# Norms fed into another stream's stages: roots spread by a split into bf16 rows, norm steps at points of their own, and half of some squares on VectorE

## The chip, the cores and the metric

The kernel is one program on the 8 cores of one Trainium2 chip. Each core handles one of 8 prompt sequences (2048 positions) and 16 of 128 sample sequences of 8 positions (128 columns), with its own copy of the weights' stream from HBM; the cores exchange nothing. The metric is device microseconds of the slowest core for one execution.

## What is computed

A step of two trunk layers and a final norm. Cut to what matters here (rmsnorm scales each position by the root of its mean square over the model dimension of 1024):

```python
for l in range(DEPTH):                       # DEPTH = 2
    sh1, sc1, g1, sh2, sc2, g2 = split(silu(c) @ w_ada[l] + b_ada[l])
    h = rmsnorm(x, norm_mix[l]) * (1 + sc1) + sh1
    if l % 2 == 0:                           # pooling groups | short gated conv
        a, xin, bg, cg = split(h @ w_in0)
        mix = concat(pool_mixer(a), bg * causal_dwconv(cg * xin)) @ w_out0
    else:                                    # spatial gating in chunks of 128 positions
        u, v = split(gelu(h @ w_uv1))
        mix = (u * spatial_gating(rmsnorm(v, g_v1), w_s1, b_s1)) @ w_out1
    x = x + g1 * mix
    h = rmsnorm(x, norm_ffn[l]) * (1 + sc2) + sh2
    ga, va = split(causal_dwconv(h @ ffn_up[l]))
    x = x + g2 * ((gelu(ga) * va) @ ffn_down[l])      # D_FF = 2816
y = rmsnorm(x, norm_final)
```

The dimensions: model 1024, pooling 512, short conv 512, gate 1024. The samples have the same weights with states of their own. Outputs are y of both groups and the states' last rows. Matmuls are bf16 with sums in fp32.

## The kernel before

**Streams and stages.** A core cuts its sequence into stream A (the first 1024 positions and the 128 sample columns; the residual xa and xs_t, the normed input ha) and stream B (the second 1024 positions; xb, hb). All lie transposed: the model dimension in 8 blocks on partitions, positions in the free direction. The stages run in the order m0A, m0B, f0A, f0B, m1A, m1B, f1A, f1B: the mixer of layer 0 for A, then for B, the ConvFFN of layer 0 for A and B, and the same for layer 1 (m1A and m1B are the spatial gating). An opening and an ending stand around them. Each engine has a program written out by hand, and the order of its instructions is fixed by these stage functions (mixer0, mixer1, ffn).

**Norms beside the other stream.** While TensorE works on one stream, the norm that the other stream needs for its next stage is laid between its work. A stage's function calls feed() at fixed points (NFEED[s] times in stage s), on each engine at the same points, and FEED[s], made by feed_table (L52), says which norm steps and which pieces of the conditioning matmul (w_ada, "ada") each call issues. The steps of one norm:

- ("sq", ti, k): ScalarE squares two blocks of the residual (128x512 each) into ha or hb, for half ti of the stream; "sqs" the sample's columns.
- "sums": TensorE multiplies 128 columns of squares with a column of ones, 8 blocks for each of 8 or 9 groups of columns (64 or 72 matmuls of 128x1), into a single PSUM bank. VectorE adds eps and puts them into rs (root_in, L1394), GpSimd raises them to the power -0.5 (root, L1874, tensor_tensor with pow), in rs_t [128, 9], fp32.
- "bcast": TensorE spreads the roots over all partitions: eight matmuls of a column of rs_t broadcast to 128x128 with an fp32 identity (spread, L715), into a pair of PSUM banks, and for stream A a ninth into a single bank.
- "rcopy": ScalarE copies the pair to rstd. "aps0" and "aps1" are the sample's products.
- ("ap", ti, k): VectorE multiplies two blocks of the residual with a scale from mod and with rstd, into bg, and ScalarE adds the shift and writes ha or hb. In f1B, ("fin", ti, k) is the same for the final norm of stream A.

Before, a stage's steps stand in one list, with None as a gap, and feed_table spreads the list evenly over the calls.

**Around them.** An FFN stage runs over 22 blocks j of 128 channels of both halves of the up-projection. In a block TensorE makes up(j, 1), a unit where there is one, and up(j, 0). A unit (unit_at, L64) is a quarter of the output columns of a down-projection: blocks j = 1 to 4 hold the four that the previous stage left, 9 to 12 and 16 to 19 (f1B: 16 and 17) those of this one. A unit's result is added to the residual by VectorE (unit_main; xb<-pp,mod,xb). Feeding calls are in units' blocks from j = 4 on, up to three per block. For each half of a block ScalarE evicts the pair to E and makes Y (scale and bias), VectorE adds two taps of the width-3 conv (Y<-E,par_t,Y), and later ScalarE's gelu and VectorE's product (R<-Y) follow. In m0A and m0B, groups P (pooling) and then, for each i of 0 to 3, x, c and b (short conv) follow each other, with a feed after each; VectorE makes the pooling's sliding sums (Y<-Y), the product E<-pp,E and two taps. In m1A and m1B, eight blocks of u and v go first; v is normed by a path of its own (rv, L1700 and L2093; v_norm makes R<-Y,rv,R).

**What limits buffers.** TensorE writes main results to pairs of banks (pp, a ring of three) and small ones to single banks (ps, a ring of two), each given out in program order by class Plan. Weights come by GpSimd's queue into seven slots, each requested when the last user of the slot is done. So an engine that falls behind holds up TensorE through a pair that isn't freed, and GpSimd's requests through a slot.

Line 671 is the helper gemm of TensorE, 1062 ScalarE's activation, 1389 VectorE's scalar_tensor_tensor, 1392 its tensor_tensor, 1397 root_in, 1866 GpSimd's weight request.

Of the kernel before, what the change touches and what calls it, by code (L numbers as in the profile page):

```python
# [12 lines left out]
D = 1024  # L13
# [29 lines left out]
NFEED = {"m0A": 39, "m0B": 33, "f0A": 33, "f0B": 33, "m1A": 39, "m1B": 37, "f1A": 33, "f1B": 25}

ADA_AT = {"m0A": (0, 8, (26, 27, 28, 29, 30, 31, 32, 33, 35, 36)), "m0B": (0, 18, (1, 6, 18, 19, 22, 27)),
          "f0A": (1, 0, (1, 3, 6, 9, 19, 20, 21, 22, 23, 25, 27, 30)), "f0B": (1, 12, (1, 5, 9, 18, 19, 21, 25, 29)),
          "m1A": (1, 20, (1, 10, 22, 29))}


def feed_table(s):  # L50

    steps, calls = NORM_STEPS[s], NFEED[s]  # L52
    layer, first, points = ADA_AT.get(s, (0, 0, ()))
    out, done = [], 0
    for c in range(1, calls + 1):
        upto = min(len(steps), -(-len(steps) * c * 20 // (17 * calls)))
        out.append(([x for x in steps[done:upto] if x is not None],
                    [(layer, first + i) for i, p in enumerate(points) if p == c]))
        done = upto
    return out  # L60
# [73 lines left out]
def make_plan():  # L134
# [104 lines left out]
    def ffn(s, samp):  # L239
        f = Feed(s)  # L240
        for j in range(22):
# [20 lines left out]
            if u is not None:  # L262
# [89 lines left out]
def build_program():  # L352
# [59 lines left out]
    ones_bf = sb("ones_bf", [128, 128], BF16)  # L412
# [38 lines left out]
    consts, id_made, sc_made = sem("consts"), sem("id_made"), sem("sc_made")  # L451
    sq_made, rs_made, bw_made, ha_made, hd_made, hs_made, as_made = (
# [115 lines left out]
    HFROM = {"m0B": "m0A", "f0A": "m0B", "f0B": "f0A", "m1A": "f0B", "m1B": "m1A", "f1A": "m1B", "f1B": "f1A"}  # L568
    FI = {s: i for i, s in enumerate(FFN)}
# [97 lines left out]
    def pe_program(e):  # L667
# [49 lines left out]

        def ada(l, p):
# [6 lines left out]
        def feed(s, f):  # L725
            steps, pieces = f.next()
            st = NST[s]
            for x in steps:
                if x == "sums":
# [3 lines left out]
                    e.wait_ge(sq_made, SQ0[s] + (17 if st == 0 else 16))  # L733
# [130 lines left out]
        def ffn(s, st):  # L864
# [11 lines left out]
            for j in range(22):  # L876
# [183 lines left out]
    def act_program(e):  # L1060
# [40 lines left out]

        def h_done(s):

            p = {"m0B": ("b", "m0A", 3), "f0A": ("b", "m0B", 3), "f0B": ("up", "f0A", 21, 0), "m1A": ("up", "f0B", 21, 0),
                 "m1B": ("u", "m1A", 7), "f1A": ("u", "m1B", 7), "f1B": ("up", "f1A", 21, 0)}[s]
            return full_of("ps", p) if s == "m1B" else full_of("pp", p)
# [111 lines left out]
        def ffn(s, st):  # L1218
# [38 lines left out]
            def up(j, c):  # L1257
# [1165 lines left out]
```

## Time and profile before

| | us |
|---|---|
| median of 3 runs | 1528.03 |
| lowest and highest run | 1527.17, 1633.7 |
| profiled execution, its own time | 1526.68 |
| its span, first to last instruction, slowest core (1) | 1525.1 |
| other cores' spans | 1515.7 to 1523.8 |
| TensorE busy on core 1 | 1428.4 (94%) |
| VectorE, ScalarE, GpSimd busy | 1037.2, 799.7, 339.4 |

The profile is of one execution on its slowest core. Times in the rows are from the start of its span. The span and the own time differ by 1.6 us that lie before the first and after the last instruction. The mean granted clock of TensorE was 0.980 on core 1, and 0.981 as the median of either half of the cores. An instruction's duration and the distance between two starts differ on TensorE, where matmuls are pipelined: distances between starts are what counts.

### The profile page before, as it was taken

The numbers are of one execution on the slowest core, as the hardware profiler recorded it, in microseconds if no ns is written. First come the engines' busy times: TensorE is split into PE (matmuls) and PEld (weight loads), VectorE is DVE, ScalarE is ACT, GpSimd is POOL, SyncE is SP. The second block draws the span as 40 slices with busy tenths as digits, with TensorE's granted clock in tenths as the row PEclk, the third lists the DMA queues.
The fourth block names the chain that finished last, engine by engine and source line by source line (L and its number), as shares of the span: only waits on it lengthen the run. The fifth ranks groups of instructions, "written<-read, shape, count | busy, mean of one in ns | idle before, by whom it ended". The sixth has DMA issues, their size and how long they took to land.

```text
span 1525.1 us, 27114 instructions; the slowest of 8 cores (1515.7 to 1525.1 us)
## 1 busy us (share of the span) xinstructions
PE 1428.4 (94%) x9294; PEld 749.6 (49%) x9294; DVE 1037.2 (68%) x1061; ACT 799.7 (52%) x978; POOL 339.4 (22%) x773
## 2 busy tenths in 40 slices
PE   1777997999999999999998999999999999999996
PEld 1444553455555544454456666545555544444444
DVE  1665566667679777758855533666858977867886
ACT  3354155557466546645545515546737764655453
POOL 2211121223233212222213002112223131212120
PEclk9998999999999999999999999999999999999998
DMA  9939638555559545546634733445444444445523
GB/s 213 214 92 165 102 65 139 102 101 105 91 90 164 102 68 97 86 81 106 105 70 70 140 53 61 74 83 95 81 81 80 86 77 73 79 70 126 137 44 111
DMA packets 62251, 151.71 MB, mean 99 GB/s; under 512 B 12962, under 2 KB 27938, under 8 KB 61604
## 3 DMA queue, kind: packets, MB, share of 16 engines
q0 software_dynamic: 33984, 120.34, 47.7%
q1 hardware_dynamic: 28132, 29.64, 6.3%
q8 instruction: 76, 1.25, 0.3%
q14 instruction: 59, 0.48, 0.1%
HBM read 252.42 MB, written 17.85 MB: 177 GB/s over the span
## 4 chain that ended last, share of the span: by engine, by line
PE 78%; DVE 7%; DMA 6%; ACT 4%; issue 4%; POOL 0%; DVEq 0%; ACTq 0%; SPq 0%; POOLq 0%
PE pp L671 72%; PE ps L671 6%; DMA wsl<-w_ada 4%; DVE Y L1389 3%; ACT Y L1062 2%; DVE R L1392 1%; ACT E L1062 1%; DVE Y L1392 1%; DMA xa<-xp 1%; ACT hb L1062 1%; DMA R<-stp 1%; ACT ha L1062 1%; DVE ha L1389 1%; DVE xb L1389 0%; DMA yp<-ha 0%
## 5 line engine op out<-in xcount | busy, mean ns | idle before, releaser
L1389 DVE SCALAR_TENSOR_TENSOR Y<-E,par_t,Y 128x1184 f32<-128x1184 f32 (+1 forms) x368 | 502.0, 1366 | 232.7 <-ACT Y L1062 177.4
L671 PE MATMUL pp<-ha,wsl 128*128 128x512 bf16 (+1 forms) x1840 | 427.5, 383 | 1.8 <-DVE xa L1389 1.0
L671 PE MATMUL pp<-R,wsl 128*128 128x512 bf16 (+2 forms) x1928 | 421.6, 375 | 0.6 <-DVE xb L1389 0.6
L671 PE MATMUL pp<-hb,wsl 128*128 128x512 bf16 x1792 | 405.1, 385 | 12.5 <-DVE xb L1389 8.0
L1062 ACT ACTIVATE E<-pp 128x1024 f32<-128x1024 f32 x192 | 196.4, 1023 | 304.7 <-PE pp L671 298.5
L671 PEld LDWEIGHTS pp<-R,wsl 128*128 128x128 bf16 x1928 | 185.2, 98 | 211.4 <-issue 1.1
L671 PEld LDWEIGHTS pp<-hb,wsl 128*128 128x128 bf16 x1792 | 175.9, 99 | 226.6 <-issue 27.2
L1062 ACT ACTIVATE Y<-E,par_t 128x1184 f32<-128x1184 f32 (+1 forms) x184 | 240.6, 1308 | 87.1 <-DVE E L1392 29.7
L671 PEld LDWEIGHTS pp<-ha,wsl 128*128 128x128 bf16 x1840 | 176.4, 99 | 193.7 <-issue 14.0
L1870 POOL COPY cffn<-E 128x2 f32<-128x2 f32 x176 | 92.5, 526 | 435.7 <-ACT E L1062 435.7
L1392 DVE TENSOR_TENSOR R<-Y 128x1184 bf16<-128x1184 f32 (+1 forms) x86 | 112.2, 1304 | 6.2 <-ACT Y L1062 5.3
L1062 ACT ACTIVATE Y<-Y 128x1184 f32<-128x1184 f32 (+1 forms) x88 | 97.9, 1112 | 17.3 <-DVE Y L1389 17.2
L1389 DVE SCALAR_TENSOR_TENSOR xa<-pp,mod,xa 128x1024 f32<-128x1024 f32 x64 | 79.8, 1278 | 31.7 <-PE pp L671 31.7
L1389 DVE SCALAR_TENSOR_TENSOR xb<-pp,mod,xb 128x1024 f32<-128x1024 f32 (+3 forms) x80 | 83.3, 1065 | 23.9 <-PE pp L671 23.9
L1062 ACT ACTIVATE Y<-pp 128x1024 f32<-128x1024 f32 x33 | 33.5, 1015 | 100.1 <-PE pp L671 70.3
L1866 POOL DMA_DIRECT2D wsl<-ffn_up x88 | 46.9, 533 | 173.7 <-PE pp L671 82.1
L671 PE MATMUL ps<-ha,wsl 128*128 128x128 bf16 x896 | 69.8, 223 | 2.6 <-DVE ha L1392 2.0
L671 PEld LDWEIGHTS ps<-ha,wsl 128*128 128x128 bf16 x896 | 59.5, 99 | 24.3 <-issue 3.6
L671 PE MATMUL ps<-sc_t,wsl 128*128 128x17 bf16 x768 | 26.9, 172 | 43.8 <-DMA wsl<-w_ada 43.5
L1062 ACT ACTIVATE E<-ps 128x128 f32<-128x128 f32 x92 | 24.4, 265 | 78.9 <-PE ps L671 73.0
L1062 ACT ACTIVATE hb<-xb 128x512 bf16<-128x512 f32 (+2 forms) x88 | 46.6, 581 | 25.5 <-DVE xb L1389 25.5
L671 PEld LDWEIGHTS ps<-sc_t,wsl 128*128 128x128 bf16 x768 | 26.0, 98 | 56.0 <-issue 49.4
(112 smaller groups left out, 998.1 us busy)
## 6 DMA issues: line engine op xcount, KB each, us to landing
wsl<-ffn_up POOLq DMA_DIRECT2D x88, 512.0 KB, 5.8
wsl<-w_ada POOLq DMA_DIRECT2D x48, 512.0 KB, 8.5
wsl<-ffn_down POOLq DMA_DIRECT2D x32, 448.0 KB, 5.1
wsl<-w_in POOLq DMA_DIRECT2D x16, 512.0 KB, 12.0
wsl<-w_out POOLq DMA_DIRECT2D x16, 512.0 KB, 6.8
wsl<-ffn_down POOLq DMA_DIRECT2D x16, 512.0 KB, 5.4
wsl<-w_uv POOLq DMA_DIRECT2D x16, 512.0 KB, 6.2
o_ffn_s<-E SPq DMA_DIRECT2D x88, 80.0 KB, 4.6
```

The source lines that it names most:

```text
L671: last = e.matmul(out, lhsT=l, rhs=r, start=start and i == 0, stop=stop and i == len(terms) - 1)
L1062: return e.activation(out=out, in_=in_, func=func, **kw)
L1389: return e.scalar_tensor_tensor(out=out, in0=in0, scalar=scalar, in1=in1, op0=op0, op1=op1)
L1392: return e.tensor_tensor(out=out, in0=in0, in1=in1, op=op)
L1866: e.dma_start(out=wsl[slot][:, 0:n], in_=src).then_inc(w_full[slot], 16)
L1870: return e.tensor_copy(out=out, in_=in_)
```

## The change

1. A new path from the roots to their spread, for the eight norms that are fed in (the opening's and the ending's keep theirs). Step "split": VectorE makes three bf16 columns out of each fp32 root (its bf16 value, the bf16 value of what is left, and of what is left then), in spl_t [128, 32], four small operations that wait for one another and for the root. Step "trans": TensorE multiplies spl_t with a bf16 identity, which gives 32 rows of 128; ScalarE copies them as bf16 to rt_t, which lies in rstd. Step "bcast": eight or nine bf16 matmuls of 32 rows, a column of sel_t (ones in the three rows of one group of positions) broadcast to 128, with rt_t; the sample's group goes first. GpSimd makes sel_t and the bf16 identity in the opening. ones_bf has one column instead of 128.
2. Feeding points: the FFN stages also call feed in j = 5 to 8, 13 to 15 and 20 and 21, 42 calls instead of 33 (f1B 36 instead of 25). For six stages NORM_AT names the call of each step: in FFN stages squares at 1 to 8, sums at 12, split 13, trans 14, bcast 16, rcopy 17, and the products spread over what is left; in m1A and m1B squares at 0 to 7, sums 10, split 12, trans 13, bcast 15, rcopy 16. m0A and m0B keep the even spreading, with split and trans in two of the gaps. The points of the conditioning pieces move.
3. In m1A and m1B the squares of half ti = 1 are made by VectorE (eight of 128x512).
4. In ScalarE's up, the wait for the pair of taps' buffer (freed) stands behind out_free; its conv_free waits for t0_made for g < 3 alone; in f1B's last block VectorE's unit_main stands ahead of mult(21).

```diff
-STEPS_A = SQ_STEPS + ["sqs", None, None, "sums", None, None, None, None, "bcast", "rcopy", None, "aps0", "aps1"] + AP_STEPS
-NORM_STEPS = {"m0A": [None] * 16 + STEPS_B, "m0B": STEPS_A, "f0A": STEPS_B, "f0B": STEPS_A,
-              "m1A": STEPS_B, "m1B": STEPS_A, "f1A": STEPS_B, "f1B": STEPS_F}
+STEPS_A = SQ_STEPS + ["sqs", None, None, "sums", None, "split", "trans", None, "bcast", "rcopy", None, "aps0", "aps1"] + AP_STEPS
+NORM_STEPS = {"m0A": [None] * 16 + STEPS_B, "m0B": STEPS_A}
+NFEED = {"m0A": 39, "m0B": 33, "f0A": 42, "f0B": 42, "m1A": 39, "m1B": 37, "f1A": 42, "f1B": 36}
+FFN_CHAIN = {"sums": 12, "split": 13, "trans": 14, "bcast": 16, "rcopy": 17}
+FFN_A = norm_at(range(1, 9), {"sqs": 9, **FFN_CHAIN, "aps0": 18, "aps1": 20}, (24, 25, 27, 28, 30, 31, 33, 34, 36, 37))
...
@@ TensorE
+        def spread_rows(out, c):
+
+            return gemm(out, [(sel_t[:, c:c + 1].to_broadcast([32, 128]), rt_t[:, :])])
...
-                    e.wait_ge(sq_made, SQ0[s] + (17 if st == 0 else 16))
+                    if s in SQ_DVE:
+                        e.wait_ge(sqd_made, 8 * SI[s] + 8)
+                        if st == 0:
+                            e.wait_ge(sq_made, SQ0[s] + 9)
+                    else:
+                        e.wait_ge(sq_made, SQ0[s] + (17 if st == 0 else 16))
...
+                elif x == "trans":
+                    out, full = single(("trans", s))
+                    e.wait_ge(spl_made, 4 * NI[s] + 4)
+                    e.wait_ge(sel_made, 4)
+                    gemm(out[0:32, 0:128], [(spl_t[:, :], idb_t[:, :])]).then_inc(full, 1)
                 elif x == "bcast":
-                    pp, full = pair(("bcast", s))
-                    e.wait_ge(rs_made, RS0[s] + 1)
-                    for c in range(8):
-                        last = spread(pp[:, c * 128:c * 128 + 128], c)
-                    last.then_inc(full, 1)
+                    e.wait_ge(*bank_read(("trans", s)))
                     if st == 0:
                         out, full = single(("bcast", s))
-                        spread(out[:, 0:128], 8).then_inc(full, 1)
+                        spread_rows(out[:, 0:128], 8).then_inc(full, 1)
+                    pp, full = pair(("bcast", s))
+                    for c in range(8):
+                        last = spread_rows(pp[:, c * 128:c * 128 + 128], c)
+                    last.then_inc(full, 1)
@@ ScalarE
+                elif x == "trans":
+                    bank, free = bank_of(("trans", s))
...
+                    act(rt_t[:, :], bank[0:32, 0:128], AF.Copy).then_inc(free, 1)
@@ VectorE
+        def split(s):
+
+            n = 4 * NI[s]
+            e.wait_ge(rs_made, RS0[s] + 1)
...
+            e.tensor_copy(out=spl_t[:, 0:9], in_=rs_t[:, :]).then_inc(spl_made, 1)
+            e.wait_ge(spl_made, n + 1)
+            tt(rr_t[:, :], rs_t[:, :], spl_t[:, 0:9], ALU.subtract).then_inc(spl_made, 1)
+            e.wait_ge(spl_made, n + 2)
+            e.tensor_copy(out=spl_t[:, 9:18], in_=rr_t[:, :]).then_inc(spl_made, 1)
+            e.wait_ge(spl_made, n + 3)
+            tt(spl_t[:, 18:27], rr_t[:, :], spl_t[:, 9:18], ALU.subtract).then_inc(spl_made, 1)
...
+                elif x[0] == "sq":
+                    _, ti, k0 = x
+                    if ti == 1 and s in SQ_DVE:
+                        e.wait_ge(*freed(("un",) + CARRY[s] + (k0 // 2, 1)))
...
+                        for k in (k0, k0 + 1):
+                            stt(H[st][:, k, 512:1024], xseg(st, k, 512, 512), 1.0 / D, xseg(st, k, 512, 512), ALU.mult,
+                                ALU.mult).then_inc(sqd_made, 1)
...
                 tap(21, 0, 0)
+                unit_main(e_first)
                 mult(21)
-                unit_main(e_first)
```

How it moves instructions, at three places of the program. TensorE in m0B, from the sums to the spread and behind it, before:

```order
L671 MATMUL ps<-ones_bf,ha 128x1 x72
L671 MATMUL pp<-hb,wsl 128x512 x8
L671 MATMUL pp<-Y,wsl 128x512 x2
L671 MATMUL pp<-hb,wsl 128x512 x24
L671 MATMUL pp<-ident,rs 128x128 x8
L671 MATMUL ps<-ident,rs 128x128
L671 MATMUL pp<-hb,wsl 128x512 x24
```

and after:

```order
L706 MATMUL ps<-ones_bf,ha 128x1 x72
L706 MATMUL pp<-hb,wsl 128x512 x8
L706 MATMUL pp<-Y,wsl 128x512 x2
L706 MATMUL pp<-hb,wsl 128x512 x8
L706 MATMUL ps<-ident_bf,spl 32x128
L706 MATMUL pp<-hb,wsl 128x512 x16
L706 MATMUL ps<-rstd,sel 128x128
L706 MATMUL pp<-rstd,sel 128x128 x8
L706 MATMUL pp<-hb,wsl 128x512 x24
```

The spread stood behind 24 matmuls of hb; the transpose stands behind 8 of them, and the spread, with the sample's matmul first, where it was. VectorE in m0B at the same place (Y<-Y are sliding sums, Y<-E,par_t,Y the two taps of conv 0), after:

```order
L1448 TENSOR_TENSOR Y<-Y 128x1024
L1445 SCALAR_TENSOR_TENSOR Y<-Y,E 128x1024
L1453 TENSOR_SCALAR rs<-ps 128x9
L1445 SCALAR_TENSOR_TENSOR Y<-E,par_t,Y 128x1024 x2
L1464 CAST spl<-rs 128x9
L1448 TENSOR_TENSOR rr<-rs,spl 128x9
L1468 CAST spl<-rr 128x9
L1448 TENSOR_TENSOR spl<-rr,spl 128x9
L1448 TENSOR_TENSOR R<-R,Y 128x1024
```

Before:

```order
L1392 TENSOR_TENSOR Y<-Y 128x1024
L1389 SCALAR_TENSOR_TENSOR Y<-Y,E 128x1024
L1397 TENSOR_SCALAR rs<-ps 128x9
L1389 SCALAR_TENSOR_TENSOR Y<-E,par_t,Y 128x1024 x2
L1392 TENSOR_TENSOR R<-R,Y 128x1024
L1392 TENSOR_TENSOR E<-pp,E 128x1024
```

The four operations of the split come behind root_in and both taps, ahead of the next product.

VectorE in m1A around the sums' root (hb<-xb are squares, R<-Y,rv,R and E<-Y,rv,R the v norms of the last blocks), before:

```order
L1389 SCALAR_TENSOR_TENSOR R<-Y,rv,R 128x8x128
L1700 TENSOR_SCALAR rv<-ssv 128x1
L1392 TENSOR_TENSOR mod<-ps,par_t 128x34
L1389 SCALAR_TENSOR_TENSOR R<-Y,rv,R 128x8x128
L1700 TENSOR_SCALAR rv<-ssv 128x1
L1397 TENSOR_SCALAR rs<-ps 128x8
L1389 SCALAR_TENSOR_TENSOR R<-Y,rv,R 128x8x128
L1389 SCALAR_TENSOR_TENSOR E<-Y,rv,R 128x1024
```

and after:

```order
L1445 SCALAR_TENSOR_TENSOR hb<-xb 128x512 x2
L1445 SCALAR_TENSOR_TENSOR R<-Y,rv,R 128x8x128
L1785 TENSOR_SCALAR rv<-ssv 128x1
L1448 TENSOR_TENSOR mod<-ps,par_t 128x34
L1445 SCALAR_TENSOR_TENSOR R<-Y,rv,R 128x8x128
L1785 TENSOR_SCALAR rv<-ssv 128x1
L1453 TENSOR_SCALAR rs<-ps 128x8
L1445 SCALAR_TENSOR_TENSOR R<-Y,rv,R 128x8x128
L1445 SCALAR_TENSOR_TENSOR E<-Y,rv,R 128x1024
L1464 CAST spl<-rs 128x9
L1448 TENSOR_TENSOR rr<-rs,spl 128x9
L1468 CAST spl<-rr 128x9
```

The last of the four pairs of squares stands ahead of a v norm, and the split (its fourth operation follows) behind both products of the last one.

VectorE in f1B, the first block with a unit after the spread (ha<-xa,par_t,rstd are the final norm's products), before:

```order
L1389 SCALAR_TENSOR_TENSOR Y<-E,par_t,Y 128x1024 x3
L1389 SCALAR_TENSOR_TENSOR ha<-xa,par_t,rstd 128x512 x6
L1392 TENSOR_TENSOR R<-Y 128x1024
L1389 SCALAR_TENSOR_TENSOR Y<-E,par_t,Y 128x1024
L1389 SCALAR_TENSOR_TENSOR xb<-pp,mod,xb 128x2x512 x2
L1389 SCALAR_TENSOR_TENSOR ha<-xa,par_t,rstd 128x512 x2
```

and after:

```order
L1445 SCALAR_TENSOR_TENSOR Y<-E,par_t,Y 128x1024 x3
L1445 SCALAR_TENSOR_TENSOR ha<-xa,par_t,rstd 128x512 x2
L1448 TENSOR_TENSOR R<-Y 128x1024
L1445 SCALAR_TENSOR_TENSOR Y<-E,par_t,Y 128x1024
L1445 SCALAR_TENSOR_TENSOR xb<-pp,mod,xb 128x2x512 x2
L1445 SCALAR_TENSOR_TENSOR ha<-xa,par_t,rstd 128x512 x2
```

Six products stood ahead of the update xb<-pp,mod,xb; two stand there now, and the others later.

## Rows read from the trace of the kernel before

**Rows 1.** The chain that ended last, by engine (the page's part 4).

```profile
PE 78%; DVE 7%; DMA 6%; ACT 4%; issue 4%; POOL 0%; DVEq 0%; ACTq 0%; SPq 0%; POOLq 0%
```

**Rows 2.** Waits of TensorE: us in total, times, longest us.

```profile
PE ps L671 <- DMA wsl<-w_ada: 43.5, 10, 25.0
PE pp L671 <- DVE xb L1389: 8.7, 4, 3.7
```

**Rows 3.** Stretches of TensorE: us, busy (instructions), granted clock, DMA share, GB/s.

```profile
714.70:720.20 5.50, 5.45 (x14) 0.51 0.88 174
...
943.60:949.40 5.80, 5.80 (x22) 0.55 0.80 143
```

**Rows 4.** Timeline of TensorE in f0A: start, us, instruction, [idle before <-releaser].

```profile
418.70 1.95 PE L671 MATMUL pp<-ident,rs 128*128 128x128 f32 x16
420.49 0.61 PE L671 MATMUL ps<-ha,wsl 128*128 128x128 bf16 x8
420.94 3.62 PE L671 MATMUL pp<-ha,wsl 128*128 128x512 bf16 x16
```

**Rows 5.** Timeline of TensorE in m0B, conv groups 0 and 1.

```profile
213.51 5.34 PE L671 MATMUL pp<-hb,wsl 128*128 128x512 bf16 x24
218.69 1.95 PE L671 MATMUL pp<-ident,rs 128*128 128x128 f32 x16
220.48 0.39 PE L671 MATMUL ps<-ident,rs 128*128 128x128 f32 x2
220.70 2.54 PE L671 MATMUL pp<-hb,wsl 128*128 128x512 bf16 x11
```

**Rows 6.** Timeline of TensorE in m0A, from the sums on, and its w_ada wait.

```profile
104.31 0.61 PE L671 MATMUL ps<-ha,wsl 128*128 128x128 bf16 x8
...
116.85 0.58 PE L671 MATMUL ps<-sc_t,wsl 128*128 128x17 bf16 x16 [4.03 <-DMA wsl<-w_ada]
```

**Rows 7.** Timeline of GpSimd: weight requests in m0A, roots in m0B and f0A.

```profile
108.92 1.66 POOL L1866 DMA_DIRECT2D wsl<-w_ada  x3 [7.99 <-PE pp L671]
...
216.25 1.83 POOL L1874 TENSOR_TENSOR rs<-rs,nh 128x9 f32<-128x9 f32 x1 [12.05 <-DVE rs L1397]
...
400.22 2.78 POOL L1874 TENSOR_TENSOR rs<-rs,nh 128x8 f32<-128x8 f32 x1 [4.72 <-DVE rs L1397]
```

**Rows 8.** Timeline of VectorE in m0B at root_in and the taps of conv 0.

```profile
215.93 0.16 DVE L1397 TENSOR_SCALAR rs<-ps 128x9 f32<-128x9 f32 x1
217.47 2.69 DVE L1389 SCALAR_TENSOR_TENSOR Y<-E,par_t,Y 128x1024 f32<-128x1024 f32 x2 [1.37 <-ACT Y L1062]
220.32 1.22 DVE L1392 TENSOR_TENSOR R<-R,Y 128x1024 bf16<-128x1024 f32 x1 [0.17 <-DVE Y L1389]
```

**Rows 9.** Timeline of VectorE in m0A, the product of conv group 0.

```profile
104.72 1.23 DVE L1392 TENSOR_TENSOR E<-pp,E 128x1024 f32<-128x1024 f32 x1 [4.67 <-PE pp L671]
```

**Rows 10.** Timeline of VectorE in f0B, products of stream A's norm.

```profile
708.34 2.74 DVE L1389 SCALAR_TENSOR_TENSOR bg<-xa,mod,rstd 128x512 f32<-128x512 f32 x4 [0.33 <-issue]
```

**Rows 11.** Timeline of TensorE where it waits for updates of xb: f0B, f1B, its end.

```profile
714.75 6.25 PE L671 MATMUL pp<-hb,wsl 128*128 128x512 bf16 x16 [3.72 <-DVE xb L1389]
...
1429.31 4.13 PE L671 MATMUL pp<-hb,wsl 128*128 128x512 bf16 x11 [3.05 <-DVE xb L1389]
...
1481.45 4.26 PE L671 MATMUL pp<-R,wsl 128*128 128x512 bf16 x19 [0.65 <-DVE xb L1389]
```

**Rows 12.** Timeline of TensorE at the sums of m1A and m1B.

```profile
832.64 0.99 PE L671 MATMUL ps<-ones_bf,hb 128*128 128x1 bf16 x32 [4.42 <-ACT hb L1062]
...
942.54 1.20 PE L671 MATMUL ps<-ones_bf,ha 128*128 128x1 bf16 x40 [2.43 <-ACT ha L1062]
```

**Rows 13.** Timeline of ScalarE in m1A, one pair of squares.

```profile
831.36 1.13 ACT L1062 ACTIVATE hb<-xb 128x512 bf16<-128x512 f32 x2
```

**Rows 14.** Timeline of VectorE in m1A, the second product of v_norm(8).

```profile
836.98 1.28 DVE L1389 SCALAR_TENSOR_TENSOR E<-Y,rv,R 128x1024 f32<-128x1024 f32 x1
```

**Rows 15.** Timeline of VectorE in f0A, the product beside the root of 400.22.

```profile
400.07 1.39 DVE L1392 TENSOR_TENSOR R<-Y 128x1184 bf16<-128x1184 f32 x1
```

More of the change, by code:

```diff
@@ L43 @@
[L43 to L47, printed above, removed]
+STEPS_A = SQ_STEPS + ["sqs", None, None, "sums", None, "split", "trans", None, "bcast", "rcopy", None, "aps0", "aps1"] + AP_STEPS
@@ new lines, with norm_at @@
+STEPS_B = SQ_STEPS + [None, None, "sums", None, "split", "trans", None, "bcast", "rcopy", None] + AP_STEPS
+FIN_STEPS = [("fin", ti, k) for ti in range(2) for k in range(0, 8, 2)]
+NORM_STEPS = {"m0A": [None] * 16 + STEPS_B, "m0B": STEPS_A}
+NFEED = {"m0A": 39, "m0B": 33, "f0A": 42, "f0B": 42, "m1A": 39, "m1B": 37, "f1A": 42, "f1B": 36}
+def norm_at(squares, chain, products, last=()):
+    return list(zip(squares, SQ_STEPS)) + [(p, x) for x, p in chain.items()] + list(zip(products, AP_STEPS)) + list(last)
@@ new lines @@
+FFN_CHAIN = {"sums": 12, "split": 13, "trans": 14, "bcast": 16, "rcopy": 17}
+FFN_A = norm_at(range(1, 9), {"sqs": 9, **FFN_CHAIN, "aps0": 18, "aps1": 20}, (24, 25, 27, 28, 30, 31, 33, 34, 36, 37))
+FFN_B = norm_at(range(1, 9), FFN_CHAIN, (18, 20, 24, 25, 27, 28, 30, 31, 33, 34))
+NORM_AT = {"f0A": FFN_B, "f0B": FFN_A, "f1A": FFN_B,
+           "m1A": norm_at((0, 2, 4, 6, 1, 3, 5, 7), {"sums": 10, "split": 12, "trans": 13, "bcast": 15, "rcopy": 16},
+                          (17, 18, 20, 21, 23, 24, 26, 27, 29, 30)),
+           "m1B": norm_at((0, 2, 4, 6, 1, 3, 5, 7),
+                          {"sqs": 8, "sums": 10, "split": 12, "trans": 13, "bcast": 15, "rcopy": 16, "aps0": 17, "aps1": 18},
+                          (19, 20, 22, 23, 25, 26, 28, 29, 31, 32)),
+           "f1B": norm_at(range(1, 9), {"sqs": 9, **FFN_CHAIN}, (),
+                          list(zip((18, 20, 24, 25, 27, 28, 29, 31), FIN_STEPS)) + [(33, "fins")])}
@@ L50, in feed_table @@
+ADA_AT = {"m0A": (0, 8, (25, 26, 27, 28, 29, 30, 31, 32, 34, 35)), "m0B": (0, 18, (0, 5, 17, 18, 21, 26)),
+          "f0A": (1, 0, (1, 2, 3, 4, 8, 13, 17, 21, 22, 23, 29, 40)), "f0B": (1, 12, (2, 4, 9, 16, 21, 23, 32, 40)),
+          "m1A": (1, 20, (0, 9, 21, 28))}
 def feed_table(s):
-    steps, calls = NORM_STEPS[s], NFEED[s]
+    calls = NFEED[s]
     layer, first, points = ADA_AT.get(s, (0, 0, ()))
[L54 to L59, printed above, removed]
@@ L568, in build_program, with h_done @@
     HFROM = {"m0B": "m0A", "f0A": "m0B", "f0B": "f0A", "m1A": "f0B", "m1B": "m1A", "f1A": "m1B", "f1B": "f1A"}
+    def h_done(s):
+        p = {"m0B": ("b", "m0A", 3), "f0A": ("b", "m0B", 3), "f0B": ("up", "f0A", 21, 0), "m1A": ("up", "f0B", 21, 0),
+             "m1B": ("u", "m1A", 7), "f1A": ("u", "m1B", 7), "f1B": ("up", "f1A", 21, 0)}[s]
+        return full_of("ps", p) if s == "m1B" else full_of("pp", p)
     FI = {s: i for i, s in enumerate(FFN)}
@@ L1100, in feed @@
                                 bias=modp(sh + k)).then_inc(ha_made, 1)
[L1102 to L1106, printed above, removed]
         def evict(out, key, func=AF.Copy, **kw):
```

75 lines of the change are left out of this document (58 added, 17 removed).

## The prediction

> **What bounds the kernel now.** I read the chain that ended last first [rows 1]: TensorE holds 78% of it, so the time is the sum of TensorE's matmuls and of the places where it stands still. Then the waits of TensorE [rows 2]: the 43.5 us behind w_ada transfers lie mostly in the opening, which the change leaves alone; what the change can reach is the norm. It reaches TensorE in three ways: as matmuls of its own (sums and spreads), as waits of the sums for squares, and as waits of the main matmuls for an update of xb that stands on VectorE behind norm products. Third, the granted clock by stretch [rows 3]: after a stop of 3.7 us TensorE ran 5.50 us at 0.51, its lower level (1.2 GHz), and after one of 2.43 us 5.80 us at 0.55. The first lost 5.5 x 0.49 = 2.7 us, the second 5.8 x 0.45 = 2.6 us. So I price a stop of 2.4 us or more at itself plus about 2.7 us, one between 1 and 2.4 us at itself plus 0 to 1.5 us.
>
> **Part 1, spreads by bf16 rows.** Eight fp32 spreads start at 418.70 and the next group at 420.49: 1.79 us; the eight bf16 matmuls of 128 columns that follow take 420.94 - 420.49 = 0.45 us [rows 4]. The new spread is bf16 of 128 columns too, with 32 rows instead of 128; taking the bf16 pace, eight cost 0.45 and the transpose 0.06: 1.79 - 0.51 = 1.28 us saved. With the sample column nine take 220.70 - 218.69 = 2.01 us [rows 5] against 0.51 + 0.06: 1.44 saved. Bounds: were the new ones only as fast as one of the two halves of an fp32 spread (112 ns), a norm would save 0.7 to 0.8; below 0.45 they can't come while they stream as many columns. Saved in f0A, m1A, f1A (3 x 1.28) and m0B, f0B, m1B, f1B (4 x 1.44): 9.6 us, at least 5.5. Not in m0A: TensorE waits 4.03 us for w_ada at 116.85 behind it [rows 6], which is released by transfers that POOL issues at 108.92 when TensorE has ended conv group b(1) [rows 7]; a saving before that only lengthens the wait.
>
> **Part 2, the split is a new station on VectorE.** Four operations of 128x9: 0.16 us each as root_in [rows 8] and 0.17 us at each of three waits of VectorE for its own result (the mark [0.17 <-DVE Y] there): 1.15 us. TensorE's transpose now waits for it, two to four matmul groups earlier than the spread waited for the root. Only where the split isn't done in time does it cost; that is decided by what stands ahead of it on VectorE, at eight places.
> m0A: split and transpose sit at the same feeding call. The split stands behind the product E<-pp,E of conv group 0, which ends at 104.72 + 1.23 = 105.95 [rows 9], so it ends at 107.1; TensorE wants the transpose at 104.31, in front of the sample matmuls [rows 6]. Stop 2.8 us, and a part of the clock, 1.6: +4.4. Not taken up by the w_ada wait, since its transfers wait for TensorE's b(1) and move along.
> m0B: the split stands behind root_in (215.93) and the two taps of conv 0, which end at 217.47 + 2.69 = 220.16 [rows 8]; it ends at 221.3. TensorE, which started its 24 matmuls at 213.51, wants the transpose after eight of them, at 213.51 + 8 x 0.216 = 215.24 [rows 5]. Even with the taps gone it would have to wait for the root, 216.25 + 1.83 = 218.08 [rows 7], and the split. Stop 6.1 us plus 2.7 of clock: +8.8. Before, 16 more matmuls stood between, and the root was ready as they ended. While TensorE stands there nothing else is late: the taps hang on a ScalarE pass that waited for VectorE.
> FFN stages: 8.7 us of matmuls stand between sums and transpose; from the sums' end root_in, the root (1.8 to 2.8 us) and two taps that wait for ScalarE take 5 to 6.5 us with the split. Slack of some 2.4 us: 0. If ScalarE, which now lays squares in j = 5 to 8, is later by more, this cover is gone (rival A).
> The FFN rcopy moves behind ScalarE's next eviction and affine pass, so the spread's pair, one of three, comes free about 1 us late: 0.3 in f0A, 1.3 f0B, 0.6 f1A, 1.3 f1B: +3.5 (0 to 8).
>
> **Part 3, feeding points.** f0B: before, four products of the norm stood in a row (bg<-xa,mod,rstd x4, 2.74 us from 708.34) [rows 10], ahead of the update that frees a pair; TensorE stood 3.72 us at 714.75 [rows 11] and lost 2.7 of clock. After, two to three pairs per block are spread over four blocks; I leave 1.0 for small new stops: -5.4. f1B: of the 8.7 us behind xb in four waits, 3.72 are f0B's, 0.65 the tail's, 3.05 that at 1429.31, so 1.25 are left [rows 2, 11]. Both f1B stops stand behind six fin products in a row, which now come two at a time: -4.3, -1.5 of clock, +0.2 left: -5.6. Tail: unit_main now stands ahead of the last product: -0.6 of the 0.65.
>
> **Part 4, squares on VectorE in m1A and m1B.** m1A: the second half of the sums waited 4.42 us for ScalarE [rows 12], which laid two squares (1.13 us) in each block [rows 13]; four such pairs, 4.5 us, go to VectorE, so the wait goes, -4.4. What is late next is the split: it stands behind both products of v_norm(8), the last from 836.98 for 1.28 us [rows 14], 4.4 us earlier now: 833.9, with the split 835.0. TensorE ends the sums at 829.2 and a group of 16 (3.45) at 832.7: a stop of 2.3 to 3, with some clock 0.5: -0.9. m1B: the second half waited 2.43 us and lost 2.6 of clock [rows 3, 12]; the sample's squares stay on ScalarE, and about 1.4 of stops stay: -3.6.
>
> A rule speaks against this part. POOL's root took 1.83 us beside other work, but 2.78 us when VectorE's R<-Y had started 0.15 us ahead of it [rows 7, 15]. The Trainium skill, "SBUF — State Buffer", section "Who interferes with whom", says that a VectorE operation with two inputs from SBUF and a GpSimd operation shut each other out, whichever starts second waiting. By that rule, squares (both inputs in SBUF) that stand near a root hold it back, some 1 us in each of m1A and m1B, on the way to the transpose; the trace agrees with the 2.78. The sum would be -7 instead of -9; it is rival D, whose price I take from the rows: 2.78 - 1.83 = 0.95 each.
>
> **Sum.** Gains 9.6 + 5.4 + 5.6 + 0.6 + 0.9 + 3.6 = 25.7; losses 4.4 + 8.8 + 3.5 = 16.7; net -9.0. The profiled execution took 1526.7 by its own time (span 1525.1), 1.3 under the median of 1528.0: 1526.7 - 9.0 + 1.3 = 1519.0.
>
> **Rivals.** A, slower: the split is late in the FFN stages too. ScalarE's squares in j = 5 to 8 delay the pass the taps wait for; from a delay of 2.4 us on, each of four norms stops TensorE, and at 3 us with 2.7 of clock they cost 4 x 5.7 = 23: 1519 + 23 = 1542. For it: VectorE waits for ScalarE all through the FFN; against: squares end in j = 9, four blocks before the split.
> B, no change: the spreads stream at 112 ns (4 less), m1A's stop costs a full clock loss (+2.5) and f0B keeps half its stop (+2.5): 1519 + 9 = 1528.
> C, more: TensorE's stops for the split lie in places where the chain goes through something else, or VectorE gets to the split in m0B before the taps' wait ends; m0B then costs 3 instead of 8.8, m0A 1 instead of 4.4, rcopy nothing: 1519 - 12.7 = 1506.
> D, contention as above: 1521.
> E, the change doesn't do what it says: the feeding points spread the products but the stop only moves, as a later update waits: f0B and f1B give 3 instead of 11: 1527.
>
> **Chances.** Forecast (1513 to 1524, D's 1521 included) 0.50, B and E 0.22, C 0.16, A 0.12. Range: from C's 1506, a little under, to between B and A: 1504 to 1534. 2% of 1528 is 31 us, about what a measurement of this kernel can tell from no change. Faster than 1497 needs C and no stop left at all: 0.04. Slower than 1559 needs A with stops twice as long: 0.03. Within: 0.93.
>
> **What would show it.** Right: in the profile after, a stop of TensorE for the split of about 6 us in m0B, 3 in m0A and m1A, none in the FFN stages; spreads starting 56 ns apart; xb waits under 2 us in sum; the sums waiting under 1 us for ScalarE. Wrong: a stop for the split in an FFN stage, spread records at 112 ns, a new wait for w_in or w_ada that grows where TensorE got faster, or an m0B without a stop.

## The result and the profile after

The changed kernel took 1520.8 us (median of 5 runs, from 1519.7) against 1528.4; the ratio is 0.9947, 95% interval 0.9932 to 0.9962. The profiled execution's span on its slowest core, again core 1, went from 1525.1 to 1519.3 us. So the change gains half a per cent: more than its own uncertainty, well within 2%. Two of the five runs (1545.1 and 1704.7 us), and one of the five before (1633.7), fell in a slower state in which one half of the cores had a lower clock, and the ratio leaves them out.

Half a per cent is what is left of two larger sums, about 12 us lost and 18 gained. The table gives the time between the same matmuls in both profiles of core 1 (the first main matmul of each stage; the last column runs to the end of the span), worked out from the two traces:

```
           opening    m0A    m0B    f0A    f0B    m1A    m1B    f1A  f1B+end
before        44.5  108.8  106.3  266.0  245.2  105.7  103.8  261.5    283.3
after         44.2  113.3  113.7  264.8  239.4  103.6  101.1  260.7    278.5
difference    -0.3   +4.5   +7.4   -1.2   -5.8   -2.1   -2.7   -0.8     -4.8
```

The differences add up to -5.8 us, which is what separates the two profiled executions; the medians of the runs are 7.6 us apart. m0A and m0B, where the weights' transfers come late, vary between cores: together 205 to 215 us before and 214 to 227 after. From f0A on the cores of one kernel mostly agree within half a us. The end is an exception on core 1: behind the last matmul it took 1.4 us more than before, while on cores 2, 4 and 6 the last column went from 283.4, 283.3 and 283.0 to 277.0.

The waits of TensorE after (us in total, times, longest), of which those of before are in [rows 2]:

```profile
PE ps L706 <- DMA wsl<-w_ada: 46.9, 13, 24.7
PE ps L706 <- DVE spl L1448: 11.4, 3, 5.9
...
PE ps L706 <- ACT hb L1111: 3.8, 3, 2.6
...
PE pp L706 <- ACT rstd L1111: 2.4, 3, 1.0
...
PE pp L706 <- DVE xb L1445: 1.0, 3, 0.4
```

What the kernel before did not have is the second row: 11.4 us behind the split. The waits behind xb fell from 8.7 us to 1.0. TensorE at the three stops, in m0A, m0B and m1A, and in f0A where there is none:

```profile
107.16 0.27 PE L706 MATMUL ps<-ident_bf,spl 128*32 128x128 bf16 x1 [2.63 <-DVE spl L1448]
...
225.25 0.27 PE L706 MATMUL ps<-ident_bf,spl 128*32 128x128 bf16 x1 [5.91 <-DVE spl L1448]
225.45 5.60 PE L706 MATMUL pp<-hb,wsl 128*128 128x512 bf16 x16
230.98 0.23 PE L706 MATMUL ps<-rstd,sel 32*128 32x128 bf16 x1
231.05 0.60 PE L706 MATMUL pp<-rstd,sel 32*128 32x128 bf16 x8
231.59 4.71 PE L706 MATMUL pp<-hb,wsl 128*128 128x512 bf16 x21
...
412.13 0.23 PE L706 MATMUL ps<-ident_bf,spl 128*32 128x128 bf16 x1
...
839.87 0.22 PE L706 MATMUL ps<-ident_bf,spl 128*32 128x128 bf16 x1 [2.83 <-DVE spl L1448]
```

These answer to [rows 5, 6]: in m0B the transpose waits 5.91 us, with 16 matmuls behind it in TensorE's order that need nothing of the split. The spread behind it is as cheap as expected: nine in 231.59 - 230.98 = 0.61 us, where nine fp32 ones took 2.01. VectorE at the same place, which answers to [rows 8]:

```profile
221.41 2.68 DVE L1445 SCALAR_TENSOR_TENSOR Y<-E,par_t,Y 128x1024 f32<-128x1024 f32 x2 [1.37 <-ACT Y L1111]
224.00 0.17 DVE L1464 CAST spl<-rs 128x9 bf16<-128x9 f32 x1
224.28 0.17 DVE L1448 TENSOR_TENSOR rr<-rs,spl 128x9 f32<-128x9 f32 x1
224.56 0.17 DVE L1468 CAST spl<-rr 128x9 bf16<-128x9 f32 x1
224.83 0.17 DVE L1448 TENSOR_TENSOR spl<-rr,spl 128x9 bf16<-128x9 f32 x1
```

The four small operations start 0.28 us apart, 1.0 in all, and could have started at 222.0, when the root was ready (GpSimd's root ran from 220.19 for 1.83 us). The two taps ahead of them end at 224.0. So of the stop, the taps cost 2.0 us and the split itself 1.0; the rest is the wait for the root. Granted clock behind that stop, and behind the 1.00 us stop in m1B (columns as in [rows 3]):

```profile
222.70:229.50 6.80, 4.25 (x11) 0.50 0.01 2
942.80:948.10 5.30, 5.30 (x23) 0.68 0.70 116
```

Behind the stop in m1A eight matmuls ran at the lower level, in 3.5 us instead of 1.7; behind the 4.42 us stop that stood in m1A before, 16 had taken 4.8 us instead of 3.45:

```profile
840.50:844.00 3.50, 3.50 (x12) 0.52 0.94 138
...
833.50:838.20 4.70, 4.70 (x21) 0.72 0.75 112
```

One more stop is new, of ScalarE's late rcopy; it stands at three places, in f0B, f1A and f1B, 1.00, 0.4 and 1.00 us:

```profile
679.86 3.61 PE L706 MATMUL pp<-R,wsl 128*128 128x512 bf16 x16 [1.00 <-ACT rstd L1111]
```

### The profile page after: what moved, and what is told of

Its sections match the earlier page's. It is cut to its first block, busy times and chain, and to the rows that moved or that the text cites. A ratio compares the mean times of both kernels' runs of the same rounds, so it can differ in the third digit from the quotient of the medians.

```text
span 1519.3 us, 26968 instructions; the slowest of 8 cores (1507.2 to 1519.3 us)
## 1 busy us (share of the span) xinstructions
PE 1418.6 (93%) x9234; PEld 735.7 (48%) x9234; DVE 1050.5 (69%) x1109; ACT 792.5 (52%) x970; POOL 325.7 (21%) x777
## 4 chain that ended last, share of the span: by engine, by line
PE 77%; DVE 7%; DMA 7%; issue 4%; ACT 4%; POOL 0%; DVEq 0%; ACTq 0%; SPq 0%; POOLq 0%
PE pp L706 71%; PE ps L706 6%; DMA wsl<-w_ada 5%; DVE Y L1445 3%; ACT Y L1111 2%; DVE Y L1448 1%; ACT E L1111 1%; DVE R L1448 1%; DMA xa<-xp 1%; DMA R<-stp 1%; ACT hb L1111 0%; DVE xb L1445 0%; DVE R L1445 0%; DVE ha L1445 0%; DMA yp<-ha 0%
## 5 line engine op out<-in xcount | busy, mean ns | idle before, releaser
L1957 POOL COPY cffn<-E 128x2 f32<-128x2 f32 x176 | 84.3, 479 | 442.2 <-ACT E L1111 442.2
L706 PE MATMUL ps<-sc_t,wsl 128*128 128x17 bf16 x768 | 26.9, 172 | 47.1 <-DMA wsl<-w_ada 46.9
L1111 ACT ACTIVATE hb<-xb 128x512 bf16<-128x512 f32 (+2 forms) x80 | 42.7, 578 | 23.0 <-DVE xb L1445 23.0
```

Of the source, the lines that this page charges most:

```text
L706: last = e.matmul(out, lhsT=l, rhs=r, start=start and i == 0, stop=stop and i == len(terms) - 1)
L1111: return e.activation(out=out, in_=in_, func=func, **kw)
L1957: return e.tensor_copy(out=out, in_=in_)
```

## The experiments

All are compared with the kernel before on the same chip; ratios are of the same kind as above. The kernel before took 1526.6 us beside m0catch, ffnearly, m1Alate and hybrid, and 1528.5 to 1528.8 beside the others, so times of the one group and of the other are 2 us apart for that alone. Stage lengths are those of core 1, between the same matmuls as in the table.

**m0late.** The transpose and what follows it later in m0A and m0B.

```diff
+NORM_AT = {"m0A": norm_at((12, 12, 13, 14, 15, 15, 16, 17), {"sums": 19, "split": 21, "trans": 23, "bcast": 25, "rcopy": 26},
+                          (27, 28, 29, 29, 30, 31, 32, 32, 33, 34)),
+           "m0B": norm_at((0, 0, 1, 2, 3, 4, 5, 6),
+                          {"sqs": 7, "sums": 9, "split": 11, "trans": 16, "bcast": 18, "rcopy": 19, "aps0": 20, "aps1": 21},
+                          (22, 23, 24, 25, 26, 27, 28, 29, 30, 31)),
```

> The changed kernel with the transpose, spread and all that follows moved to later feeding calls in m0A (transpose at call 23 instead of 21) and in m0B (16 instead of 12); the split stays. Theory (the two stops for the split, 2.6 and 5.9 us, cost 4.4 and 8.8 us with their clock): no stop for the split there, m0A about 4 us and m0B about 9 us shorter, 1520.8 - 12 = 1509 us. Rival (the stops are hidden by the waits for w_ada and w_in that come behind them): those waits grow by as much, the time stays within 2 us of 1520.8.

1516.1 us, 0.9918 (0.9905 to 0.9931): a miss of 7 us. The two stops were gone (2.8 us behind the split are left, in m1A), but the rival was not right either. The first matmuls of f0A waited:

```profile
265.60 1.01 PE L711 MATMUL ps<-ha,wsl 128*128 128x128 bf16 x8 [5.82 <-ACT ha L1116]
```

The last products of the norm had moved four calls later with everything else, and ScalarE writes ha from them. TensorE in m0B was relieved of one wait and given another of the same size. **m0catch** packs the products closer:

```diff
-                          (22, 23, 24, 25, 26, 27, 28, 29, 30, 31)),
+                          (21, 22, 22, 23, 24, 24, 25, 26, 26, 27)),
```

> As m0late, but the products of m0B are packed closer, so that the last stands at call 27 as before. Theory (m0late lost in a new wait of f0A's first matmuls for the last norm products, 5.8 us, what it won at the split): that wait goes, 1516.1 - 7 = 1509 us. Rival (it was a weight transfer all along): within 2 us of 1516.

1509.3 us, 0.9888 (0.9854 to 0.9922), as expected; the wait of 5.82 us fell to 1.14. m0A and m0B took 213.7 us on its slowest core (5), against 227.0 on the changed kernel's slowest. So the two stops were on the path, and their going is worth 9 us (0.9947 - 0.9888 of 1528) to 11.5 us (the medians); the stops and the clock behind them add up to 12.0.

**points.** Part 1 undone: the fp32 spreads, and no split.

```diff
-                    e.wait_ge(*bank_read(("trans", s)))
+                    e.wait_ge(rs_made, RS0[s] + 1)
...
-                        last = spread_rows(pp[:, c * 128:c * 128 + 128], c)
+                        last = spread(pp[:, c * 128:c * 128 + 128], c)
```

> The changed kernel without part 1: the fp32 spreads of before at the changed kernel's feeding points, no split, no transpose. Theory (sum of the steps): m0A -4.2, m0B -8.8, m1A -3.3 for the stops that go, +9.6 for the spreads (three at 1.28, four at 1.44): 1520.8 - 6.7 = 1514 us, so the bf16 path as placed costs more than it gives. Rival (the stops are absorbed and only the spreads count): 1520.8 + 9.6 = 1530 us.

1509.7 us, 0.9872 (0.9857 to 0.9887), 11 us faster than the changed kernel, though its spreads should take 9.6 us more by the forecast's count. m0A and m0B fell from 227.0 to 216.3, m1A from 103.6 to 99.8; the FFN stages rose by 0.9 (f0A), 1.4 (f0B), 0.8 (f1A) and 0.7 (f1B). I had expected 1514: m1B did not rise by 1.44 but fell by 0.6, of which below; m1A fell by 3.8 where I had 2.0; and the four FFN stages together rose by 3.8 where I had 5.4.

**bf16only.** Part 1 alone on the kernel before: the even feeding points, squares on ScalarE, none of the small edits.

```diff
-NORM_STEPS = {"m0A": [None] * 16 + STEPS_B, "m0B": STEPS_A}
+NORM_STEPS = {"m0A": [None] * 16 + STEPS_B, "m0B": STEPS_A, "f0A": STEPS_B, "f0B": STEPS_A,
+              "m1A": STEPS_B, "m1B": STEPS_A, "f1A": STEPS_B, "f1B": STEPS_F}
...
-    SQ_DVE = ("m1A", "m1B")
+    SQ_DVE = ()
```

> Part 1 alone on the kernel before: split, transpose and bf16 spreads, with the even feeding points, all squares on ScalarE and none of the small edits. Theory: -9.6 for seven spreads, +13.2 in m0A and m0B, and some 3 for a stop in m1A, whose sums still wait 4.4 us for ScalarE; f0B and f1B keep their stops behind xb: 1528.4 + 6.6 = 1535 us. Rival (bf16 spreads alone bring most of the gain): 1528.4 - 9.6 = 1519 us.

1534.8 us, 1.0040 (1.0006 to 1.0073): slower than before, as expected. Its waits:

```profile
PE pp L690 <- DVE xb L1428: 8.6, 4, 3.7
PE ps L690 <- DVE spl L1431: 8.5, 2, 5.9
PE ps L690 <- ACT hb L1095: 8.2, 4, 4.4
```

Two stops behind the split, m0A and m0B, and none in m1A, where I had expected one: there the even points leave the transpose further behind the sums. m0A and m0B took 227.2 us against 215.1 before; the waits for squares (8.2) and for xb (8.6) are the old ones. The other six stages gained 4.4 us on core 1, of the 8.2 that their spreads should save. m1A and f1B gained nothing. In m1A the 16 matmuls behind the sums took 5.85 us, and 4.76 before; in f1B the reason is open.

**sqact.** The squares on VectorE undone (Part 4 of the prediction, point 3 of the change): all squares of m1A and m1B on ScalarE.

```diff
-    SQ_DVE = ("m1A", "m1B")
+    SQ_DVE = ()
...
-           "m1A": norm_at((0, 2, 4, 6, 1, 3, 5, 7), {"sums": 10,
+           "m1A": norm_at(range(8), {"sums": 10,
```

> The changed kernel with all squares of m1A and m1B on ScalarE, in calls 0 to 7. Theory: the sums of m1A wait about 4.4 us for ScalarE again, those of m1B 2.4 and lose 1.5 to 2.6 of clock, and the split's stop in m1A stays at 2.8, since v_norm(8) shifts with ScalarE: 1520.8 + 8 = 1529 us. Rival (contention: VectorE's squares hold back the roots and cost as much as they give): within 2 us of 1520.8.

1529.0 us, 0.9995 (0.9975 to 1.0014), as expected: m1A 108.1 instead of 103.6, m1B 104.2 instead of 101.1. TensorE in m1A:

```profile
832.78 0.94 PE L706 MATMUL ps<-ones_bf,hb 128*128 128x1 bf16 x32
835.94 0.99 PE L706 MATMUL ps<-ones_bf,hb 128*128 128x1 bf16 x32 [2.22 <-ACT hb L1111]
836.79 6.13 PE L706 MATMUL pp<-ha,wsl 128*128 128x512 bf16 x16
845.49 0.27 PE L706 MATMUL ps<-ident_bf,spl 128*32 128x128 bf16 x1 [2.56 <-DVE spl L1448]
```

The sums wait 2.22 us and not 4.4 (the squares stand in calls 0 to 7, before in 0 to 8), but the granted clock behind them was 0.58, and 16 matmuls span 6.1 us where they span 3.6 at the full clock; the stop for the split stays. In m1B the sums wait 4.16 us, where I had 2.4. So VectorE's squares are worth 4.5 + 3.1 = 7.6 us by the stages and 8.2 by the times, as much as the whole change brings. VectorE's squares do hold GpSimd up, as rival D had it, without effect: roots of a single column beside them, and without them, in the changed kernel:

```profile
830.04 0.90 POOL L2180 TENSOR_TENSOR rv<-rv,nh 128x1 f32<-128x1 f32 x1 [2.35 <-DVE rv L1785]
833.28 0.54 POOL L2180 TENSOR_TENSOR rv<-rv,nh 128x1 f32<-128x1 f32 x1 [2.34 <-DVE rv L1785]
...
836.04 1.65 POOL L1961 TENSOR_TENSOR rs<-rs,nh 128x8 f32<-128x8 f32 x1
```

The first ran while VectorE made squares from 829.85 to 831.1, 0.90 us instead of 0.54. Of the 17 such roots of the gating stages eight took 0.86 to 0.99 us in the changed kernel; in sqact all took 0.54 to 0.57. The norm's own root at 836.04 took 1.65 us, as it did before the change (at 835.65), though VectorE's R<-Y,rv,R, with two inputs from SBUF, started at 836.17 beside it and took its usual 1.28. The rule of the Trainium skill, "SBUF — State Buffer", section "Who interferes with whom", that the operation that starts second waits, fits the first pair and not this one: there VectorE started second, and nothing shows that it waited.

**ffnearly.** The FFN transposes one call earlier.

```diff
-FFN_CHAIN = {"sums": 12, "split": 13, "trans": 14, "bcast": 16, "rcopy": 17}
+FFN_CHAIN = {"sums": 12, "split": 13, "trans": 13, "bcast": 16, "rcopy": 17}
```

> The changed kernel with the FFN transposes one call earlier, at 13, the same call as the split. In its trace the split ends 3.2 us ahead of the transpose in f0A, 2.8 in f1A, 2.2 in f0B and f1B, counting 0.25 us from its end to TensorE's start, and a call is 3.9 to 4.8 us of matmuls. Theory (slack as in the sum): four stops of 1.2 to 1.8 us and some clock, +6 to +10: 1529 us. Rival (TensorE's stop is taken up by a wait behind it): within 2 us of 1520.8.

1527.2 us, 0.9992 (0.9961 to 1.0022). Seven waits behind the split instead of three; the four new ones took 1.58, 1.22, 1.44 and 1.21 us. f0A, f0B, f1A and f1B rose by 4.8, 1.4, 1.5 and 1.5 us. In f0A a second wait came with it, for ScalarE's copy of the transpose, which stands behind other work there and keeps a single bank:

```profile
408.56 0.22 PE L706 MATMUL ps<-ident_bf,spl 128*32 128x128 bf16 x1 [1.58 <-DVE spl L1448]
408.79 0.55 PE L706 MATMUL ps<-sc_t,wsl 128*128 128x17 bf16 x16
410.95 1.86 PE L706 MATMUL ps<-R,wsl 128*128 128x128 bf16 x16 [1.60 <-ACT rstd L1111]
```

So the slack that I had summed for the FFN stages is real, and less than a call deep: this is rival A's mechanism, at stops of 1.2 to 1.6 us where A had 3.

**m1Alate.** The transpose of m1A one call later.

```diff
-{"sums": 10, "split": 12, "trans": 13, "bcast": 15, "rcopy": 16},
-                          (17, 18,
+{"sums": 10, "split": 12, "trans": 14, "bcast": 16, "rcopy": 17},
+                          (18, 18,
```

> The changed kernel with m1A's transpose at call 14, spread at 15 to 16 and rcopy at 17, the first products at 18. Theory (the stop of 2.83 us for the split behind both products of v_norm(8), with its clock): eight matmuls of 512 more stand ahead, 1.7 us; the stop falls to 1.1 us, m1A from 107 to about 104.5, 1518 us. Rival (spread and rcopy, later, hold up the products): no gain.

1519.1 us, 0.9958 (0.9926 to 0.9990). The call took the transpose past eight matmuls of 128 columns and not of 512, so the stop only fell from 2.83 to 2.40 and m1A from 103.6 to 102.9. That fall says little, as the unchanged m1A took between 101.9 and 106.3 us on the cores of the other runs (last section). The time is no different from the changed kernel's by these intervals; the experiment moved too little to tell the theories apart.

**hybrid.** The bf16 path in the four FFN norms, fp32 spreads in the four mixer norms.

```diff
+    SPLIT = ("f0A", "f0B", "f1A", "f1B")
...
+                    f_spread = spread_rows if s in SPLIT else spread
```

> The changed kernel with the bf16 path in the four FFN norms alone; m0A, m0B, m1A and m1B keep the fp32 spread at the same calls. Theory (a split on VectorE pays where matmuls cover it, and not in the mixers): mixers as in the points kernel (m1A 103.2, m1B 116.7 us), FFN stages as in the changed kernel, so 0.9 + 1.4 + 1.1 + 1.1 = 4.5 us less than the points kernel: 1509.7 - 4.5 = 1505 us. Rival (the FFN's part is lost in the waits for ScalarE's rcopy): 1509.7 us.

1505.4 us, 0.9865 (0.9819 to 0.9912). The time is as expected, the parts are not. Against points, beside which the kernel before was 1.9 us slower, the ratios leave 1.1 us, well within their intervals. On core 1 the four FFN stages fell by 0.9, 0.8, 0.5 and 0.7, which is 2.9 us and not 4.5, and m1B rose by 1.4 for the clock alone (last section).

**rcopy16.** The FFN rcopy in the spread's own call.

```diff
-FFN_CHAIN = {"sums": 12, "split": 13, "trans": 14, "bcast": 16, "rcopy": 17}
+FFN_CHAIN = {"sums": 12, "split": 13, "trans": 14, "bcast": 16, "rcopy": 16}
```

> The changed kernel with the FFN rcopy at call 16, the spread's own, so that ScalarE copies the spread ahead of its next eviction and affine pass. Theory (the late rcopy keeps the spread's pair and stops TensorE 2.4 us in three FFN stages): these waits go, 1520.8 - 2.4 = 1518.4 us. Rival (ScalarE then waits for the spread and delays its eviction by as much): 1520.8 us.

1522.9 us, 0.9932 (0.9893 to 0.9971): the runs spread too much to tell 2.4 us, the lowest was 1515.5. The profile tells: no wait of a pair behind rstd is left, f0B took 238.3 us instead of 239.4, f1A 260.1 instead of 260.7 and f1B without the end 236.4 instead of 237.5.

**best, best2 and hybrid_rc.** best puts m0catch, an fp32 spread in m1A alone and rcopy16 together; hybrid_rc is hybrid with rcopy16.

```diff
+    SPLIT = ("m0A", "m0B", "f0A", "f0B", "m1B", "f1A", "f1B")
```

> What the runs point to, put together: m0A and m0B as in m0catch, the fp32 spread in m1A alone, rcopy at call 16 in the FFN stages. Theory (the parts are worth what they were alone): 1509.3 - 3.6 (m1A 103.2 instead of 106.8) - 2.4 = 1503 us, faster than both kernels. Rival (weight transfers in m0A and m0B take the gains there): 1506 us or more.

> The same kernel as best, once more, since there the cores of one half ran m0B at a lower clock in the profiled run (118.6 us on core 4 against 103.8 on core 1) and the runs spread from 1502 to 1542. Theory: 1503 us where nothing disturbs it, as in three of the seven runs. Rival (m0B with late transpose is itself prone to this): medians above 1510 again, while hybrid_rc beside it stays even.

> hybrid with rcopy at call 16 in the FFN stages. Theory: the 2.9 us that rcopy16 showed in f0B, f1A and f1B (1.2, 0.5 and 1.1) come on top: 1505.4 - 2.9 = 1502.5 us. Rival: VectorE and ScalarE have no room for it beside the fp32 mixers, 1505.

best gave 1516.7 us in seven runs from 1502.1 to 1601.4, 0.9847 (0.9794 to 0.9899), too spread to conclude from; run again as best2 it gave 1503.1, 0.9833 (0.9820 to 0.9847), from 1501.5 to 1504.6. hybrid_rc gave 1502.8, 0.9832 (0.9818 to 0.9846). Both beat both kernels; hybrid_rc does it with the original mixers' spreads, and gains 26.0 us where the change gains 7.6. In best2's waits a stop behind the split of 0.9 us is left. It is in m1B, on the five cores where TensorE kept its clock there, or most of it; in the changed kernel 16 matmuls at a lower clock had covered the split:

```profile
PE ps L712 <- DVE spl L1458: 0.9, 1, 0.9
...
PE pp L712 <- DVE xb L1455: 0.7, 2, 0.4
```

## Why the prediction was right, and where its terms were off

The forecast was 1519 and the time 1520.8; the places of the stops for the split were right. The sum was -9.0 us, against -7.6 between the medians and -5.8 between the profiled executions. It came that near in part by luck: m1B's term was off by 2.3 us, the spreads' by at least 1.6, and in m1A and in the FFN stages errors cancelled.

- **The spreads** (Part 1, 9.6 us): the pace is as taken, starts 55 to 67 ns apart, most of them 56. The worth is less. In the FFN stages, where nothing else differs, points shows 0.9, 1.4, 0.8 and 0.7: 3.8 us for 5.4. Yet f0A, f0B and f1A came within 0.3 us of their forecasts (-1.0, -5.5 and -0.7), so the feeding points and the small edits must have given there what the spreads did not. No run takes those two apart.
- **m0A** (+4.4): stop 2.63 us, the two groups behind it 5.3 us (107.35 to 112.64) for 3.9, stage +4.5. **m0B** (8.8 less 1.44 for its spread): stop 5.91, stage +7.4, and 16 matmuls behind the stop took 5.53 us for 3.45, so 2.1 of clock where I had 2.7. m0catch shows both on the path. The w_ada waits behind the two stops grew, from 4.03 to 4.75 us and from 4.70 to 5.95, and TensorE's in sum from 43.5 to 46.9. A w_ada wait that grows was one of my signs of being wrong. It does not come from the stops alone, since points, without them, has 46.4; what it costs is open.
- **FFN without a stop, slack 2.4**: the split ended 2.4 us (f0B, f1B) to 3.5 us (f0A) ahead of the transpose's start. ffnearly shows what stood behind it.
- **rcopy** (+3.5): 2.4 us of waits in pairs, and 2.9 us in the stages where rcopy16 takes them away. Right in mechanism, a fifth to a third too large.
- **f0B** (-5.4, with the spread and rcopy -5.5): stage -5.8; the stop of 3.72 us of [rows 11] and its lower clock are gone. bf16only, without the new points and the small edits, has it still.
- **m1A** (-0.9, with the spread -2.2): stage -2.1, stop 2.83. Two errors cancel in it. The old stop of 4.42 us had cost 1.3 us of clock behind it, which I left out, and the new one cost 1.8 where I had 0.5.
- **m1B** (-3.6, with the spread -5.0): stage -2.7. The term was mis-sized by 2.3 us, in two halves. I left 1.4 us for small stops: 1.00 us of waiting for the sample's squares was there, but TensorE lost 1.7 us of clock behind it (5.30 us at 0.68); and the first sample matmuls of f1A waited 1.14 us for ScalarE's last write of ha, which I had not looked for. Nor had I looked at the split there: it ended 0.9 us ahead of the transpose's start, and only because those matmuls were slow.
- **f1B** (-5.6, with the spread, rcopy and tail -6.3): with the end -4.8. Both stops behind xb are gone. The miss of 1.5 is of this core: behind the last matmul it took 1.4 us more, while VectorE's last products waited 2.35 us for an output transfer and 0.99 before. On cores 2, 4 and 6 the same stretch fell by 6.0 to 6.4.
- **How the change splits** I had not said. Taken alone, VectorE's squares were 4.4 + 3.6 = 8.0 us of my sum, and undoing them cost 8.2; the -0.9 of m1A is what is left of its 4.4 once the split's stop is paid. So they are worth the whole net gain, and the other parts about cancel.

Of the rivals, A's mechanism exists and needs one call less of cover. C's time, 1506, was passed by removing the stops (1503), not by finding them off the path. D's mechanism is there without a price that shows. Its price was misread as well: 2.78 us is a root of eight columns and 1.83 one of nine, and one of eight took 1.65 at other times, so the row gave 1.13 and not 0.95. B and E did not come.

## What to carry to other kernels

A station added to a chain that is fed into another stream's work (here a split on VectorE between a root and its spread) costs nothing or several us, and the matmuls that it saves don't decide which: find what stands ahead of it in that engine's fixed order, when the next engine wants it, and move either the consumer or the products behind it, both. Here the cheaper spread paid where the matmuls covered the split by more than 2 us (the FFN stages), and the best kernels are those that use it just there, or that give it the cover.

When a step is moved later, move what follows closer together too: m0late traded a stop of 5.9 us for one of 5.8 at the end of the same chain. And price a stop by its wait plus what TensorE's clock loses behind it, which in m0A, m0B and m1A was a third to two thirds of the wait on top. Take that part as a range: it can also be nothing, as the next section shows.

## What the runs showed of the hardware that I had not expected

The same stop did not cost the same clock. In m1B, TensorE waited 1.00 us in the sums both in the changed kernel and in points; behind it the clock was 0.68 in the one [the windows above] and full in the other:

```profile
930.96 1.14 PE L706 MATMUL ps<-ones_bf,ha 128*128 128x1 bf16 x40 [1.00 <-ACT ha L1111]
931.96 5.34 PE L706 MATMUL pp<-hb,wsl 128*128 128x512 bf16 x24
...
931.90:937.20 5.30, 5.30 (x33) 1.00 0.75 115
```

16 matmuls took 5.2 us there in the changed kernel and 24 took 5.2 in points, which is why points gained 2 us in m1B that no sum of matmuls and waits had. In points TensorE had stopped nowhere in m1A, while the changed kernel had stood 2.83 us some 100 us earlier. That is not the cause: hybrid has no stop in m1A either and the same instructions in m1B, and yet it lost 1.3 to 1.7 us behind the same stop on all eight cores. In one execution of hybrid_rc, cores 0, 2, 5 and 7 lost nothing and cores 1, 3, 4 and 6 lost 1.7. The same windows on core 5 of hybrid, and on cores 7 and 1 of hybrid_rc:

```profile
927.30:932.60 5.30, 5.30 (x24) 0.68 0.69 114
...
928.40:933.70 5.30, 5.30 (x34) 1.00 0.72 123
...
926.00:931.30 5.30, 5.30 (x24) 0.68 0.73 111
```

Longer stops can go free too. In ffnearly, which leaves m1A alone, the stop for the split in m1A was 2.84 us on cores 4 and 5. Behind it the eight matmuls of 512 columns took 1.8 us on the one and 2.8 on the other, and m1A 101.9 and 103.3. So the wait of a stop can be forecast to a tenth of a us here, and the clock behind it only as a range; what decides it these runs do not show.
